# Reordering the delta rule's last level, the first two attention heads and the bias load in a two-block kernel

## The edit

The attention bias arrives laid out by the host, in two transfers of a full ring slot instead of four of half a slot. On ScalarE, in the delta rule, the copies of the 64 level (X64) and of the last level (Y6) go ahead of others (decays, attention keys); in step 0 the gate block 3 and the query tiles come behind the transposed copies, and GpSimd's zeros wait for a weight slot instead of the end of gate block 3. The scores of heads 0 and 1 go ahead of the chunk outputs of step 3 on TensorE, and their maxima and divisions are interleaved with those outputs on VectorE; ScalarE's Sqrt moves behind the first two Exps. The tile `sc` moves. The split of one weight slot goes behind the low parts of `m1T` 0 and 1.

```diff
-        sc = carve(Z, 3, 512)
+        sc = carve(Z + 4096, 3, 512)
 # TensorE
             values(3)
-            chunk_outputs(3)
...
             na_scores(0)
+            chunk_outputs(3)
 # SyncE
-                    for r in range(2):
-                        row = 2 * t + r
-                        sp.dma_start(bias[t][64 * r:64 * r + 64, :, :], rpb_bands[:, :, (3 - row) * 64:(7 - row) * 64])\
-                          .then_inc(S("bias_in"), 16)
+                    sp.dma_start(ring[:, (s % RING) * SLOT:(s % RING + 1) * SLOT], biases[t, :, :])\
+                      .then_inc(S("bias_in"), 16)
 # GpSimd
-            summed(pool, ("g1_3", 1))
+            freed(pool, SPLIT_SLOTS[23])
             for d in range(2):
                 nc.gpsimd.memset(Xt[d], 0.0).then_inc(S("zeros"), 1)
 # ScalarE, delta rule
                 if n == 0:
                     second_level_to_64(n)
-                    gate_block(3)
-                    for t in range(2):
-                        evacuate(("dqT", t), dqT[:, :, t * P:(t + 1) * P], by128)
                     act.wait_ge(S("zeros"), 2)
                 diagonal(n, lambda d: (early32[d][1 - d], late32[d][1 - d]), "Xt_late")
                 if n:
+                    second_level_to_64(n)
                     if n == 1:
                         decays(3, 0, 0)
                     elif n == 2:
                         evacuate(("nakT", 0), nakT[:, 0, :, :], by128)
-                    second_level_to_64(n)
                 second_level_transposed(n)
+                if n == 0:
+                    gate_block(3)
+                for d in range(2):
+                    ps, free = take(act, ("Y6", n, d))
+                    copy(Yl[d][late[d], :], ps[late[d], :]).then_inc(free, 1)
                 if n == 1:
                     decays(3, 0, 1)
                 elif n == 2:
                     evacuate(("nakT", 1), nakT[:, 1, :, :], by128)
-                for d in range(2):
-                    ps, free = take(act, ("Y6", n, d))
-                    copy(Yl[d][late[d], :], ps[late[d], :]).then_inc(free, 1)
                 if n == 0:
+                    for t in range(2):
+                        evacuate(("dqT", t), dqT[:, :, t * P:(t + 1) * P], by128)
                     decays(2, 0, 0)
 # ScalarE, attention
-            act.wait_ge(S("on"), 1)
-            A(on, hn[:, 0:2, 0:8], ACT.Sqrt, bias=eps6, scale=1.0 / 64).then_inc(S("on2"), 1)
             for i in range(17):
+                if i == 2:
+                    evacuate(("napT", 1), pT[:, 1, :])
+                    act.wait_ge(S("on"), 1)
+                    A(on, hn[:, 0:2, 0:8], ACT.Sqrt, bias=eps6, scale=1.0 / 64).then_inc(S("on2"), 1)
...
-                if i:
+                if i and i != 2:
 # VectorE (chunk_output(n, d) is one d of the old chunk_outputs(n))
-            chunk_outputs(3)
...
+            dve.wait_ge(S("bias_in"), 16 * 2)
+            highest(0)
+            highest(1)
+            chunk_output(3, 0)
+            weighted(0)
+            chunk_output(3, 1)
+            weighted(1)
             for t in range(2):
                 link(mul(sq2[:, 0:512], odn[:, t, :], odn[:, t, :]))
                 ins = V_.tensor_reduce(hn[:, t, 0:8], heads(sq2[:, 0:512]), AX, ALU.add)
...
-            dve.wait_ge(S("bias_in"), 16 * 4)
-            highest(0)
-            highest(1)
+            highest(2)
             dve.wait_ge(S("on2"), 1)
             link(V_.reciprocal(on, on))
             dve.wait_ge(S("gate_inputs"), 2)
             delta_normed(0)
-            weighted(0)
-            for i in range(2, 16):
+            delta_normed(1)
+            for i in range(3, 16):
                 highest(i)
                 weighted(i - 1)
-                if i == 2:
-                    delta_normed(1)
...
             gated(0, 0, 1)
-            part(SPLIT_0 + 2)
             merged_lo(0)
             merged_lo(1)
+            part(SPLIT_0 + 2)
             gated(0, 1, 1)
```

More of the change, by code:

```diff
@@ L79, with build @@
 SPLIT_L = SLOTS_L
-def build(nc, stream, const, const_2, par1, par2, ln_params, rpb_bands, x_in, ctx_in, positions, out):
+def build(nc, stream, const, const_2, par1, par2, ln_params, biases, x_in, ctx_in, positions, out):
     f32 = mybir.dt.float32
@@ L2384, in state_outputs, with chunk_output @@
                         link(add(odn[:, t, :], odn[:, t, :], dtmp))
[L2386 to L2393, removed]
+            def chunk_output(n, d):
+                t = ORDER[d][n]
+                if n == 2:
+                    moved(dve, ("QS", n, d))
+                ps, free = take(dve, ("PO", n, d))
+                add(odn[:, t, :], odn[:, t, :], ps).then_inc(free, 1)
+                moved(dve, ("PO", n, d))
             part(21)
@@ L2423, in _ @@
             state_outputs(3)
-            chunk_outputs(2)
+            chunk_output(2, 0)
+            chunk_output(2, 1)
             query_factors(3, 0)
             query_factors(3, 1)
-            chunk_outputs(3)
             sq2 = mtmp
@@ L2959, in layout @@
     bands = bands.reshape(64, 8, 7 * 64)
+    biases = np.stack([np.concatenate([bands[:, :, (3 - row) * 64:(7 - row) * 64].reshape(64, SLOT)
+                                       for row in (2 * t, 2 * t + 1)]) for t in range(2)])
     const, const_2 = constants()
@@ L2962, in layout @@
         "stream": np.stack(stream_of(pieces)), "const": const, "const_2": const_2, "par1": par1, "par2": par2, "ln_params": ln,
-        "rpb_bands": bands, "x_in": x["x"][0], "ctx_in": x["ctx"][0],
+        "biases": biases, "x_in": x["x"][0], "ctx_in": x["ctx"][0],
         "positions": np.ascontiguousarray(x["positions_2"][0].reshape(2, P).T.astype(np.int32)),
```

## The program it belongs to

```python
# delta rule, per chunk of 64 tokens, per head, forward and backward
a_mat = tril(kb @ k.T * decay, -1) + eye        # inverted level by level: 16, 32, 64, 128
v_new = u - w @ S
o     = q_dec @ S + (q @ k.T * decay) @ v_new   # "chunk output"
S     = S * g_tot + k_dec.T @ v_new
# neighbourhood attention, 8 heads of 64, 256 own + 256 context keys
s  = q @ [k_own, k_ctx].T ; s[own] += bias      # bias: -inf outside the window
o  = softmax(s) @ [v_own, v_ctx]
# merge
u_na = (o_na * silu(z_na)) @ w_o_na
u_dn = (rmsnorm(o_dn) * silu(z_dn)) @ w_o_dn
y    = (sigmoid(g_na) * u_na + sigmoid(g_dn) * u_dn) @ w_out
```

## Where the time went without the edit

| what | value |
|---|---|
| time, median of 3 runs | 1690.71 us (1689.44 to 1690.81) |
| profiled execution, its own time | 1690.24 us |
| its span | 1688.3 us |
| TensorE (PE) busy | 1636.3 us, 97% |
| VectorE (DVE) busy | 1072.7 us, 64% |
| ScalarE (ACT) busy | 838.2 us, 50% |
| GpSimd (POOL) busy | 56.4 us, 3% |
| chain that ended last | PE 90%, DVE 5%, DMA 2%, ACT 2%, issue 2% |
| granted TensorE clock, mean | 0.994 |

### Its profile

How to read it: one execution, slowest core, us unless ns; L and a number is a source line. 1 busy time by engine, 2 the same in 40 slices (tenths; PEclk the granted TensorE clock), 3 DMA queues, 4 the chain that set the end, 5 groups by cost and what they waited for, 6 DMA issues and landing times.

```text
span 1688.3 us, 24236 instructions
## 1 busy us (share of the span) xinstructions
PE 1636.3 (97%) x9896; PEld 1337.7 (79%) x9896; DVE 1072.7 (64%) x1626; ACT 838.2 (50%) x1223; POOL 56.4 (3%) x56
## 2 busy tenths in 40 slices
PE   6999998889999999999999999999999999999998
PEld 3878877775688888878878888888888878788886
DVE  3779666856665457656876545655466558865554
ACT  3444576644444445646454444544444645554442
POOL 0000133110000000000000000000000000000000
PEclk9999999999999999999999999999999999999999
DMA  9333431021575555534455555655555434555552
GB/s 366 151 139 111 153 98 28 3 77 69 189 276 181 194 186 212 185 141 157 168 203 196 177 198 178 251 186 177 196 195 204 175 128 172 191 189 193 176 194 105
DMA packets 41518, 285.52 MB, mean 169 GB/s; under 512 B 4417, under 2 KB 6593, under 8 KB 8001
## 3 DMA queue, kind: packets, MB, share of 16 engines
q1 hardware_dynamic: 39664, 270.71, 44.8%
q0 software_dynamic: 1744, 13.27, 2.0%
HBM read 282.91 MB, written 1.05 MB: 168 GB/s over the span
## 4 chain that ended last, share of the span: by engine, by line
PE 90%; DVE 5%; DMA 2%; ACT 2%; issue 2%; SPq 0%; POOL 0%; DVEq 0%; ACTq 0%; POOLq 0%
PE psum L439 86%; PE psum L442 3%; DMA ring<-stream 1%; DVE ring_lo L2074 1%; DMA arena<-stream 1%; ACT arena L1596 0%; DVE arena L2068 0%; DVE cst L2074 0%; DVE cst L2068 0%; DVE cst L2312 0%; ACT w_hi L1596 0%; DVE arena L2559 0%; ACT cst L1596 0%; DVE arena L2564 0%; DVE sblk L2141 0%
## 5 line engine op out<-in xcount | busy, mean ns | idle before, releaser
L2074 DVE TENSOR_TENSOR ring_lo<-ring,w_hi 128x1024 fp32r<-128x1024 f32 x416 | 489.1, 1221 | 219.7 <-ACT w_hi L1596 218.7
L1596 ACT ACTIVATE w_hi<-ring 128x1024 fp32r<-128x1024 f32 x416 | 415.8, 1053 | 283.9 <-DMA ring<-stream 231.4
L439 PE MATMUL psum<-w_hi,xT_hi 128*128 128x512 f32 (+1 forms) x1184 | 452.0, 391 | 3.8 <-ACT w_hi L1596 1.9
L439 PE MATMUL psum<-w_hi,xT_lo 128*128 128x512 f32 (+1 forms) x1184 | 446.8, 387 | 0.2
L439 PE MATMUL psum<-ring_lo,xT_hi 128*128 128x512 f32 (+1 forms) x1184 | 446.8, 386 | 0.0
L439 PEld LDWEIGHTS psum<-w_hi,xT_hi 128*128 128x128 f32 x1184 | 221.9, 188 | 49.8 <-issue 5.4
L439 PEld LDWEIGHTS psum<-w_hi,xT_lo 128*128 128x128 f32 x1184 | 222.0, 188 | 46.2 <-DVE xT_lo L2074 0.9
L439 PEld LDWEIGHTS psum<-ring_lo,xT_hi 128*128 128x128 f32 x1184 | 222.6, 188 | 43.8
L2068 DVE TENSOR_TENSOR arena<-psum,arena 128x256 f32<-128x256 f32 (+2 forms) x148 | 73.6, 509 | 146.8 <-ACT arena L1906 123.7
L1596 ACT ACTIVATE arena<-psum 128x512 f32<-128x512 f32 (+5 forms) x157 | 82.6, 556 | 152.6 <-PE psum L439 117.6
L439 PE MATMUL psum<-w_hi,hfT_hi 128*128 128x512 f32 x352 | 137.7, 391 | 0.0
(11 more groups left out here) (252 smaller groups left out, 1827.0 us busy)
## 6 DMA issues: line engine op xcount, KB each, us to landing
ring<-stream SPq DMA_DIRECT2D x249, 1024.0 KB, 4.8
arena<-ln_params POOLq DMA_DIRECT2D x6, 1024.0 KB, 6.7
arena<-par POOLq DMA_DIRECT2D x2, 1730.0 KB, 10.0
arena<-stream SPq DMA_DIRECT2D x3, 1024.0 KB, 7.0
ring<-rpb_bands SPq DMA_DIRECT2D x4, 512.0 KB, 5.9
cst<-const POOLq DMA_DIRECT2D x1, 1728.0 KB, 7.4
arena<-x_in SPq DMA_DIRECT2D x1, 1024.0 KB, 5.8
arena<-ctx_in SPq DMA_DIRECT2D x1, 1024.0 KB, 8.8
```

Source lines behind the costliest of these rows:

```text
L439: owe(nc.tensor.matmul(o, lhsT, rhs, start=first, stop=last), sem)
L1596: return A(o, i, ACT.Copy)
L2074: return V_.tensor_tensor(o, a, b, ALU.subtract)
```

## Timing with the edit

Change in run time: -0.15%.

| | before | changed |
|---|---|---|
| time, median of 14 runs | 1690.45 us (1688.82 to 1691.88) | 1687.85 us (1684.93 to 1691.30) |
| ratio, 95% interval | | 0.9985 (0.9979 to 0.9992) |
| profiled execution, its span | 1690.24, 1688.3 us | 1685.96, 1684.0 us |
| mean granted TensorE clock | 0.994 | 0.996 |

The kernel is 1.4 to 3.5 us faster by the interval. The two profiled executions differ by 4.3 us and the medians by 2.6 us: the time varies from run to run by more than what is looked for, so a part of the change is judged by timed runs, and a trace only says what happened in its own execution. Of all the executions timed for this document one, of the kernel with four transfers of 8 KB pieces, was slow: it took 3339 us and is left out of that kernel's ratio.

A forecast was written before the change was run, and what follows sets the result against it. The prediction took TensorE, busy 97% of the span, to bound the kernel; 1.5 + 0.6 + 1.4 + 0.5 = 4.0 us took 1690.7 to 1686.7 us. Allowing for losses in later waits, it said 1686.9 us, range 1684.9 to 1689.3 us.

The forecast's parts named there:

- The bias is loaded long before it is used, so its transfers give nothing: Bias load of the attention: its transfers were predicted to bring no gain, because the bias arrives long before its use.
- Delta rule, step 0: First block: gate block 3 behind the inverse copies and earlier zeros let ScalarE fill its 1.52 us hole: 1.5 us less.
- Delta rule, step 2: First block: TensorE waits 2.0 us for last-level copies; one of two key copies ahead moves behind: 0.6 us less.
- Attention entry: Heads 0 and 1 ahead of chunk outputs remove most of TensorE's 4.24 us wait, head 2 comes late: 1.4 us less.
- the wait of 4.24 us: At the entry of attention, TensorE's wait for the first divided head; the prediction had most of it removed.
- the old wait of 1.11 us: TensorE's wait at 387.5 us, which the prediction had reached about 1.4 us earlier.
- The rival that the prediction named: Attention entry: Sqrt's wait and table loads hold up Exp and PSUM banks, costing 4 us: 1692 us; chance of slower 0.05.
- Merge: In the merge, low parts no longer behind a slot's split; TensorE's 1.28 us wait shrinks by 0.5 us.

## Review

### Why the time came out in the range, and for another reason than predicted

The main cause is the bias load, to which the prediction gave nothing: its early transfers in halves held up the load of TensorE's next instructions. With the two full-slot transfers alone the kernel was faster by a factor of 0.9983 (0.9974 to 0.9991); with everything but them the factor was 1.0003 (0.9994 to 1.0012). The forecast of 1686.9 us lies near the measured 1687.85 us, but its 4.0 us were made of terms that measured close to nothing, and the term that it left out brought about 2.9 us. That the two came out alike is luck. The gain is 0.15%, which is "within 0.2%", to which the prediction gave a chance of 0.37, against 0.58 for more.

- "The bias is loaded long before it is used, so its transfers give nothing": this is the step that failed. It is true that nothing waits for the bias, and holding it back by 12 us did no harm. But the transfers of its first slot were issued at 242.7 us, beside a stretch in which TensorE runs through its instructions fast (128 products of 32x32 in 1.29 us). In all five traces with four early half-slot transfers TensorE then stood for 1.6 to 2.4 us, put down to no engine and no transfer of data; with the same four transfers 12 us later it stood 0.22 us, with two full-slot ones not at all. The granted clock went with it: it was at half for 6.8 us in those five, for 3.4 us in two of the others and for none in the changed kernel (0.87, 0.93 and 1.00 over 240 to 266 us). Stop and clock together are 2 to 5 us of that stretch. The transfer's shape matters by its length: in halves the traffic lasted until 3.3 to 3.8 us after the 32x32 products began, whole until 1.4 us after.
- What the stop is: TensorE waiting for instructions. Each of its 34 stops longer than 0.3 us with no releaser, in eight traces, ends 1.2 to 1.6 us after a packet of 16 KB landed on an instruction queue. Counted from the start of the 32x32 products, that packet began at 2.8 to 3.4 us and landed at 4.3 to 4.9 us in the five traces with early halves, while TensorE stopped at 3.9 us; with the same transfers 12 us later it landed at 2.7 us, with full-slot ones at 2.1 us. Wherever the bias came early, in halves or whole, the packet began 0.2 to 0.5 us before the last bias packet ended. That it was queued behind the data is the reading of these times; the traces do not say when it was asked for. The Trainium skill, "Runtime: NRT & Kernel Launch", section "Instruction fetch mechanics", says that each engine's instructions stream in through its own DMA queue in 16 KiB blocks of 256, with 128 KiB held for TensorE. The packet size here agrees with it. It also says that this is mostly hidden; here a second stop of 1.7 to 2.2 us stood in the same stretch in every trace, with no bias traffic beside it, and the measurement decides.
- Delta rule, step 0, predicted 1.5 us for putting gate block 3 behind the copies of the inverse, into ScalarE's idle 1.52 us: that hole was filled as said, but the prediction did not follow the PSUM banks. The query transposes take the two banks of gate block 3; with its Sigmoids behind eight copies TensorE waited 1.69 us for them, and a hole of 1.82 us opened behind the copies. The first products of step 1 came 0.26 us earlier, counted from the copy of the 64 level.
- Delta rule, step 2, predicted 0.6 us for one key copy fewer ahead of the last-level copies: TensorE's two waits for ScalarE's copies did shrink by 0.6 us (from 1.04 to 0.56 and from 1.99 to 1.86 us), but it then waited 1.2 us for VectorE and stood 1.9 us for nothing that the profile names, where it had stood 0.7 us; the state came no earlier (28.1 us after that of step 1 before, 28.3 us after). ScalarE's new order in all steps of the delta rule, with the earlier zeros and nothing else, measured 0.9999 (0.9990 to 1.0008). A 1 MB load that GpSimd issues lies in those microseconds. In all eight traces TensorE's instruction packet begins 0.2 to 0.6 us before that load's last packet ends, and the copy of the state follows 4.6 to 5.1 us after that end, whether ScalarE's part is changed or not. So the load seems to hold TensorE's instructions back as the bias did, and with them what the reordering won; no experiment moved that load.
- Attention entry, predicted 1.4 us for heads 0 and 1 ahead of the chunk outputs: the two early heads removed the wait of 4.24 us, and the late third Exp, behind a Sqrt with a table load on each side, made one of 3.53 us. The prediction followed that Exp to the third head's division, and missed that the product of the first two heads needs the bank of the third head's scores. Counted from the copy of the state of step 2, the products behind the old wait of 1.11 us came 0.4 us earlier in the trace, and not 1.4 us (40.8 us before, 40.4 us in all three traces with the new entry). Alone the new entry measured 1.0001 (0.9992 to 1.0010), which is 1.4 us faster at the best. The clock was at half for about 7 us at the entry before and for about 10 us after the change, as the rows below show; but with the entry alone it was 6.8 us too, so the longer spell is not tied to the new order. The rival that the prediction named, a Sqrt that makes the entry 4 us slower, did not come: the entry's waits went from 5.9 to 5.4 us.
- Merge, predicted 0.5 us for the low parts of the merged rows ahead of a weight slot's split: in the right direction, and half the size. TensorE's wait for them is 1.01 us in both traces with the new order and 1.28 us in the six others. It is too small to be seen in timed runs.

The granted clock at the entry, before (the last figure but two of each row):

```profile
376.00:378.00 2.00, 0.00 (x0) 0.00 (x0) 1.90 (x6) 2.00 (x6) 0.00 (x0) 0.73 0.00 0
378.00:380.00 2.00, 1.12 (x4) 0.72 (x4) 1.93 (x6) 0.53 (x2) 0.00 (x0) 0.50 0.00 0
380.00:382.00 2.00, 1.90 (x8) 1.48 (x10) 1.93 (x5) 1.46 (x4) 0.00 (x0) 0.50 0.00 0
382.00:384.00 2.00, 2.00 (x16) 1.26 (x16) 1.71 (x5) 0.78 (x2) 0.00 (x0) 0.56 0.00 0
```

After:

```profile
374.00:376.00 2.00, 1.23 (x16) 1.20 (x16) 1.93 (x5) 0.62 (x2) 0.00 (x0) 0.81 0.00 0
376.00:378.00 2.00, 0.71 (x6) 0.41 (x3) 1.93 (x5) 0.78 (x2) 0.00 (x0) 0.50 0.00 0
...
382.00:384.00 2.00, 2.00 (x10) 1.23 (x12) 0.49 (x2) 0.88 (x3) 0.00 (x0) 0.50 0.04 8
384.00:386.00 2.00, 2.00 (x19) 1.79 (x20) 1.84 (x6) 0.00 (x0) 0.00 (x0) 0.63 0.00 0
```

What is missing to 1.00 adds up to (0.27 + 0.50 + 0.50 + 0.44) x 2 = 3.4 us before and (0.19 + 4 x 0.50 + 0.37) x 2 = 5.1 us after, and twice that is the time at half clock. Where the clock falls, work after the stop is done at half speed, so the stop costs more than its own length. Whether it falls, and for how long, differs from one execution to the next. From the state copy of step 2 to the first w_out product the five traces with the old entry took 89.4 to 90.4 us, the three with the new one 89.0 to 90.3 us; the shortest, 89.0 us, is the new entry with half clock for 6.8 us, and the two at 90.3 us had it for 10.2 us.

### What to carry to other kernels

A load that nobody waits for can still cost: look at what TensorE does while it is in flight, and keep loads away from stretches of many tiny matmuls. Where the profile puts TensorE's idle time down to "issue", look for an instruction packet that landed just before its end and for the data traffic ahead of that packet, and write a tile to all 128 partitions in one transfer. Before counting a reordered copy as a gain, name the PSUM bank that each product behind it will open, and who has to empty it.

### What the hardware showed that was not expected

- TensorE stopped for 1.6 to 2.4 us with no semaphore to wait for, 3.9 us into a stretch of 32x32 products and the wide ones behind them, when about 1 MB of data traffic ran beside them until 3.3 us or more into it; it stopped for 0.22 us at most when the traffic ended by 1.4 us or came later.
- All 34 stops of TensorE longer than 0.3 us without a releaser, in eight traces, ended 1.2 to 1.6 us after a 16 KB packet of an instruction queue had landed.
- A slot of 1 MB in two halves of 64 partitions took 5.0 us of traffic with 8 KB pieces and 5.3 to 5.5 us with 1 KB pieces; to 128 partitions at once it took 3.5 us, at up to 442 GB/s.
- After two stops of 2.42 and 2.13 us close together the granted clock was 0.50 for about 5 us while TensorE was busy again; where only one stop of about 2 us was left it was at half for 3.4 us in two traces and did not fall in one.
